# Moving the state product and the diagonal copies within the chunk loop of a hybrid RWKV-7 and attention trunk

## The edit

Four things are done. The product of the old state with the decayed a (lines 811 to 816) moves on PE from between the products `y4` and the transposes `tok2` to behind `y5`; it now closes the sum in `B_Z`, and the product of N with the values opens it. That second product moves ahead of the `bon` product. `dtt5` moves ahead of the `gate` products. The four copies of the diagonal blocks into `TIT` move from POOL to ACT, between the exponentials and `tok2`, and ACT copies `y5` before `z`.

```diff
@@ -600,10 +600,9 @@
         lev_act = Track("levels_act", ["y0", "y1", "y2", "y3"])
         lev_dve = Track("levels_dve", ["mtc", "i", "x0", "tt", "ti", "i0", "tt0", "i1", "tt1", "i2", "tt2", "i3", "tt3"])
         lev_pool = Track("levels_pool", ["x"])
-        inv_pe = Track("inverse_pe", ["p1_0", "p1_1", "p2_0", "p2_1", "tok1", "tok3", "y4", "tok2", "dtt4", "dt4", "z",
-                                      "y5", "dtt5"])
-        inv_act = Track("inverse_act", ["tok1", "tok3", "half", "y4", "tok2", "z", "y5"])
-        inv_pool = Track("inverse_pool", ["full"])
+        inv_pe = Track("inverse_pe", ["p1_0", "p1_1", "p2_0", "p2_1", "tok1", "tok3", "y4", "tok2", "dtt4", "dt4", "y5",
+                                      "z", "dtt5"])
+        inv_act = Track("inverse_act", ["tok1", "tok3", "half", "y4", "full", "tok2", "y5", "z"])
         inv_dve = Track("inverse_dve", ["m0", "m1", "n0", "n1", "t4", "tt4_0", "tt4_1", "tt5"])
         st_pe = Track("state_pe", ["u", "o"])
         sums_pe = Track("state_sums_pe", ["s"])
@@ -808,12 +807,6 @@
                     for h in range(8):
                         m = MM(block_bank(B_H, 32)[q1, h], MTRB[q0, h, 0, q1], TIC[q0, h], start=True, stop=True)
                 inv_pe.done(m, "y4")
-                if state:
-                    st_dve.wait(t, c, "s2_1")
-                else:
-                    t.wait_ge(state_zero, 1)
-                for p in range(4):
-                    MM(bank(B_Z)[:, p], ARBK[:, s, A_, p], SP_[:, p], start=(p == 0), stop=False, skip_group_check=True)
                 inv_act.wait(t, n, "tok1")
                 to_tokens("tok2")
                 inv_act.wait(t, n, "y4")
@@ -827,33 +820,37 @@
                 for h in range(8):
                     m = MM(block_bank(B_H, 32)[q1, 8 + h], TTC[q1, h], YLC[q1, h], start=True, stop=True)
                 inv_pe.done(m, "dt4")
+                inv_act.wait(t, n, "tok3")
+                for h in range(8):
+                    MM(PS[:, B_Z, RH * h:RH * h + RH], NTRK[:, h, 0], TOK[:, 2, RH * h:RH * h + RH],
+                       start=(h == 0), stop=False, skip_group_check=True)
             if prep:
                 prep_dve.wait(t, e, "kkn")
                 prep_pool.wait(t, e, "rk2")
                 prep_pe.done(MM(bank(B_PREP), blk, T7[:, :], start=True, stop=True), "bon")
             if inv:
-                inv_act.wait(t, n, "tok3")
-                for h in range(8):
-                    m = MM(PS[:, B_Z, RH * h:RH * h + RH], NTRK[:, h, 0], TOK[:, 2, RH * h:RH * h + RH],
-                           start=False, stop=True, skip_group_check=True)
-                inv_pe.done(m, "z")
                 inv_act.wait(t, n, "half")
                 inv_dve.wait(t, n, "tt4_1")
                 for h in range(8):
                     m = MM(block_bank(B_H, RH)[low, h], MTRB[top, h, 0, low], TI5[top, h], start=True, stop=True)
                 inv_pe.done(m, "y5")
+                if state:
+                    st_dve.wait(t, c, "s2_1")
+                else:
+                    t.wait_ge(state_zero, 1)
+                for p in range(4):
+                    m = MM(bank(B_Z)[:, p], ARBK[:, s, A_, p], SP_[:, p], start=False, stop=True, skip_group_check=True)
+                inv_pe.done(m, "z")
+                inv_act.wait(t, n, "y5")
+                for h in range(8):
+                    m = MM(block_bank(B_H, RH)[top, h], Y5[low, h], TIT[low, h, low], start=True, stop=True)
+                inv_pe.done(m, "dtt5")
             if state:
                 out_dve.wait(t, c, "m1")
                 for p in range(4):
                     m = MM(bank(B_OUT)[:, p], LOR[:, 2, p * P:(p + 1) * P], GL[:, c * P:c * P + P],
                            start=True, stop=True)
                 out_pe.done(m, "gate")
-            if inv:
-                inv_act.wait(t, n, "y5")
-                inv_pool.wait(t, n, "full")
-                for h in range(8):
-                    m = MM(block_bank(B_H, RH)[top, h], Y5[low, h], TIT[low, h, low], start=True, stop=True)
-                inv_pe.done(m, "dtt5")
 
         def body_act(act, n):
 
@@ -929,15 +926,21 @@
                 prep_act.wait(act, e, "e1")
                 prep_act.done(A(T3[:, :], T3[:, :], ACT.Exp, scale=KAPPA), "e2")
             if inv:
+                lev_dve.wait(act, n, "tt3")
+                if state:
+                    st_pe.wait(act, c, "u")
+                for q in range(4):
+                    m = nc.scalar.copy(TIT[quarter(q), :, quarter(q)], TTC[quarter(q)])
+                inv_act.done(m, "full")
                 tokens("tok2")
             if prep:
                 prep_dve.wait(act, e, "end")
                 prep_act.done(A(GS[:, e % 2], GSR[:, :], ACT.Exp, scale=-KAPPA), "g")
             if inv:
+                inv_pe.wait(act, n, "y5")
+                inv_act.done(nc.scalar.copy(Y5[RH:P], block_bank(B_H, RH)[RH:P]), "y5")
                 inv_pe.wait(act, n, "z")
                 inv_act.done(nc.scalar.copy(ZZ[:, :], PS[:, B_Z]), "z")
-                inv_pe.wait(act, n, "y5")
-                inv_act.done(nc.scalar.copy(Y5[RH:P], block_bank(B_H, RH)[RH:P]), "y5")
 
         def body_dve(dve, n):
 
@@ -1119,18 +1122,6 @@
                 prep_pool.done(TT(T7[:, :], T0[:, :], part(e, 0), ALU.mult), "rk")
                 prep_pool.wait(pool, e, "rk")
                 prep_pool.done(TT(T7[:, :], T7[:, :], vb(V_RK), ALU.mult), "rk2")
-            if inv:
-                lev_dve.wait(pool, n, "tt3")
-                if state:
-                    st_pe.wait(pool, c, "u")
-                if prep:
-                    prep_pool.wait(pool, e, "rk2")
-                else:
-                    lev_pool.wait(pool, n, "x")
-                for q in range(4):
-                    m = nc.gpsimd.tensor_copy(TIT[quarter(q), :, quarter(q)], TTC[quarter(q)])
-                inv_pool.done(m, "full")
-                inv_pool.wait(pool, n, "full")
             if state:
                 out_dve.wait(pool, c, "m1")
                 out_pool.done(TT(part(c, 4), part(c, 4), vb(V_LW), ALU.mult), "m2")
```

## What the kernel has to compute

```python
def rwkv7_scan(r, w, k, v, a, b):
    ...
    def step(state, inp):
        r_t, w_t, k_t, v_t, a_t, b_t = inp
        sa = jnp.einsum("bhvk,bhk->bhv", state, a_t)
        state = (state * w_t[:, :, None, :] + sa[..., None] * b_t[:, :, None, :]
                 + v_t[..., None] * k_t[:, :, None, :])
        return state, jnp.einsum("bhvk,bhk->bhv", state, r_t)
    ...

def conv_rwkv_mixer(h, ...):
    proj = h @ w_in
    ...                       # gated depthwise convolution -> y_a
    out = rwkv7_scan(r_h, hs(decay), k_h, v_h, -kk, kk * a_h)
    ...                       # group norm, bonus, gate -> y_b
    return jnp.concatenate([y_a, y_b], axis=-1) @ w_out

def reference(x, ...):
    for layer in range(2):    # layer 0: conv_rwkv_mixer, layer 1: swa_sink_mixer
        x = x + mixer(rms_norm(x, norm_mix[layer]), ...)
        x = x + squared_relu_mlp(rms_norm(x, norm_mlp[layer]), mlp_up[layer], mlp_down[layer])
    return x
```

## Where the time went without the edit

| | |
|---|---|
| median of 3 runs | 2560.15 us (2558.34 to 2563.2) |
| the profiled execution | 2563.2 us, span 2560.1 us |
| busy in the span | PE 2438.1, DVE 1062.8, ACT 638.8, POOL 231.6 us |
| the stretch of the chunk loop, 342 to 644 us | PE 277.57, DVE 214.66, ACT 116.22, POOL 62.04 us busy in 302 us, granted clock 0.91 |
| one chunk of it, 440 to 478 us | PE 35.50, DVE 30.96, ACT 16.77, POOL 8.04 us busy in 38 us, granted clock 1.00 |

### One profiled run, no edit

How to read it: one execution, slowest core, us unless ns; L and a number is a source line. 1 busy time by engine, 2 the same in 40 slices (tenths; PEclk the granted TensorE clock), 3 DMA queues, 4 the chain that set the end, 5 groups by cost and what they waited for, 6 DMA issues and landing times.

```text
span 2560.1 us, 39002 instructions
## 1 busy us (share of the span) xinstructions
PE 2438.1 (95%) x16722; PEld 1990.7 (78%) x16722; DVE 1062.8 (42%) x1286; ACT 638.8 (25%) x970; POOL 231.6 (9%) x180
## 2 busy tenths in 40 slices
PE   6999979999899999999999999788999999999999
PEld 5888867777778888888888788446788888888887
DVE  3344478784333333333333432773333333333332
ACT  4011034432222211211121222563222112111212
POOL 0000022211140000000000400332300000000000
PEclk7999989996899999999999999999999999999999
DMA  3221100001111111111111121000111111111112
GB/s 111 66 87 44 30 2 4 3 3 51 38 37 56 43 49 49 49 49 49 42 57 41 44 55 36 1 0 27 39 53 47 49 49 49 49 45 45 56 43 82
DMA packets 166329, 110.81 MB, mean 43 GB/s; under 512 B 3583, under 2 KB 163669, under 8 KB 166229
## 3 DMA queue, kind: packets, MB, share of 16 engines
q1 hardware_dynamic: 163756, 100.39, 13.0%
q0 software_dynamic: 2416, 8.91, 1.1%
q10 hardware_dynamic: 56, 0.01, 0.0%
HBM read 102.49 MB, written 6.29 MB: 42 GB/s over the span
## 4 chain that ended last, share of the span: by engine, by line
PE 89%; DVE 7%; issue 2%; ACT 1%; DMA 0%; SPq 0%; DVEq 0%; POOL 0%; ACTq 0%
PE ps L263 70%; PE ps L308 7%; PE ps L663 2%; PE ps L685 1%; PE ps L1362 1%; DVE probs L1390 1%; DVE softmax_stats L1395 1%; PE ps L1176 1%; PE ps L1331 1%; PE ps L694 1%; DVE probs_t_b L1423 0%; DVE diag_x L981 0%; PE ps L816 0%; DVE stage L1700 0%; PE ps L809 0%
## 5 line engine op out<-in xcount | busy, mean ns | idle before, releaser
L263 PE MATMUL ps<-h_hi,w_hi 128*128 128x512 f32 x1856 | 579.3, 394 | 23.1 <-DVE h_lo L1707 10.1
L263 PE MATMUL ps<-h_lo,w_hi 128*128 128x512 f32 x1856 | 576.1, 392 | 0.0
L263 PE MATMUL ps<-h_hi,w_lo 128*128 128x512 f32 x1856 | 575.2, 391 | 0.0
L224 ACT CAST w_hi<-w_raw 128x1024 fp32r<-128x1024 f32 x180 | 189.4, 1052 | 950.8 <-PE ps L263 845.2
L263 PEld LDWEIGHTS ps<-h_hi,w_hi 128*128 128x128 f32 x1856 | 348.3, 189 | 97.9 <-issue 14.8
L263 PEld LDWEIGHTS ps<-h_hi,w_lo 128*128 128x128 f32 x1856 | 351.1, 189 | 73.9
L263 PEld LDWEIGHTS ps<-h_lo,w_hi 128*128 128x128 f32 x1856 | 351.1, 189 | 73.8
L476 DVE TENSOR_TENSOR residual<-residual,ps 128x1024 f32<-128x1024 f32 x128 | 156.1, 1220 | 340.5 <-PE ps L263 277.5
L228 DVE TENSOR_TENSOR w_lo<-w_raw,w_hi 128x1024 fp32r<-128x1024 f32 x180 | 219.5, 1219 | 99.1 <-ACT w_hi L224 99.1
L263 PE MATMUL ps<-mlp_hi,w_hi 128*128 128x512 f32 x768 | 237.0, 390 | 0.0
L263 PE MATMUL ps<-mlp_lo,w_hi 128*128 128x512 f32 x768 | 236.5, 389 | 0.0
(11 more groups left out here) (251 smaller groups left out, 2251.4 us busy)
## 6 DMA issues: line engine op xcount, KB each, us to landing
w_raw<-in_mlp_up SPq DMA_DIRECT2D x64, 512.0 KB, 3.9
w_raw<-in_mlp_down SPq DMA_DIRECT2D x64, 512.0 KB, 3.3
w_raw<-in_w_in_ab SPq DMA_DIRECT2D x26, 512.0 KB, 3.8
w_raw<-in_w_qkv SPq DMA_DIRECT2D x10, 512.0 KB, 3.8
x_in_tile<-in_x POOLq DMA_DIRECT2D x8, 512.0 KB, 4.3
w_raw<-in_w_out_ab SPq DMA_DIRECT2D x8, 512.0 KB, 3.6
w_raw<-in_w_o SPq DMA_DIRECT2D x8, 512.0 KB, 3.5
out<-out_chunk SPq DMA_DIRECT2D x8, 512.0 KB, 3.2
```

Of the source, the lines that this page charges most:

```text
L224: nc.scalar.copy(WH[:, slot], WR[:, slot]).then_inc(w_hi, 1)
L263: m = nc.tensor.matmul(acc(a_slot, half), ww, xx[:, k, half * HALF:(half + 1) * HALF], start=first, stop=last)
```

## Timing with the edit

Slower: a run takes 1.6% more time than it did.

The changed kernel takes 2605.31 us (median of 4 runs, 2592.68 to 2610.88) against 2561.68 us before (4 runs): 1.0158 times the time before, 95% interval 1.0114 to 1.0204. It is slower by about 44 us. The profiled execution took 2603.31 us with a span of 2599.9 us.

A forecast was written before the change was run, and what follows sets the result against it. VectorE was taken to set each tail's end, with PE the limit behind its idle stretches. Six middle chunks at 0.93 us (5.6) plus 2 us for first and last made 7.6, taken as 7: 2553.1 us, range 2548.5 to 2558.5.

The forecast's parts named there:

- VectorE sets the end of each tail: Chunk tail: VectorE waits 1.87 us for `dt4`, then runs without a stop to line 1096; PE idles 0.48 us before `u`.
- the move lets it start earlier: Behind `y4`: taking the state product from ahead of `dt4` starts VectorE's run about 1.1 us earlier.
- 0.48 + 0.17 + 0.28 = 0.93 us: PE's idle before `u`, line 742 and line 685 goes, in each of six middle chunks: 5.6 us in all.
- The rival that was named: ScalarE copies `y5` about 1 us late, delaying `dtt5`, `gate` and the next diagonal products: about 2566 us; no separate chance given.
- the 0.4 us of slack: Tail: `y5` copied by about 476.7 us, while PE finishes the moved state product, which `dtt5` must follow, at about 477.1 us.
- The forecast of 2566 us on that side: Whole kernel's time if ScalarE reaches `y5` about 1 us late behind the diagonal copies; no separate chance given.
- The change removes no work from PE: Chunk tail: the state product, about 1.1 us, only moves from ahead of `dt4` to behind `y5`.

## Looking back

### Why the prediction was wrong

**The main cause.** The change made TensorE lose its clock in most chunks of the loop. The granted clock over the chunk loop (342 to 644 us) went from 0.91 to 0.78: in a typical chunk it fell to 0.50, which is 1.2 instead of 2.4 GHz, at the 32x32 products of `dtt4` and `dt4` or the product of N behind them, and stayed there for 20 to 24 us, while TensorE was busy without a gap. Such a body takes 44.4 to 47.0 us instead of 35.9. Time before was 2561.68 us, after 2605.31 us, ratio 1.0158 (1.0114 to 1.0204). Two steps of the change do it together. The first takes 1.1 us of 128x128 products (the state product) out of a long run of small ones; moved alone, it cost 0.72%. The second puts the 64x64 products `dtt5` between the state product and the gate products, which keeps the low clock from ending after about 10 us; with this step alone undone, the changed kernel was down from 1.58% to 0.72% over the kernel before. In the profiles of the two kernels where the state and gate products stand next to each other, 8 of 11 falls between 360 and 615 us were over in 10.2 us or less; in the two with `dtt5` between them and nothing added, 1 of 10 was. That the clock and the place behind `y4` matter, and not the order of waits, is shown by four useless 128x128 products put where the state product had been: the changed kernel then took 2566 us instead of 2605, with 0.92 for the clock in the loop, in spite of the added work. The same four products put behind `y5` instead left it at 2584.55 us.

The runs one by one agree with the clock as the cause of practically the whole loss. The kernel before alone lay between 2542.94 us, at 0.982 over the whole run, and 2577.69 us, at 0.965, about 2.0 us for each 0.001 of the clock; that line, carried on to the changed kernel's 0.952, gives an estimate of 2603 us, and it took 2605.31. A gain of some 5 us from shorter waits is too small to be told in this comparison.

**What was right.** The prediction said that VectorE sets the end of each tail because it waits for `dt4`; that the move lets it start earlier; and that PE would lose 0.48 + 0.17 + 0.28 = 0.93 us of idle time per chunk. In the one body of the profile that kept its clock all through, these three waits are gone, and it took 35.22 us against 35.91 before, a gain of 0.69 us; VectorE's wait there was 1.08 us instead of 1.87, so it started 0.79 us earlier and not the 1.1 us of the product. Five more bodies at full clock, in the three other kernels with the state product moved and nothing added, took 34.87 to 35.97 us, so the gain is there but its size varies. Where the clock stayed up, this mechanism held, at about three quarters of the forecast size.

**The rival that was named.** ScalarE, it was feared, would be late with `y5` because of the block copies. It was not: in that body it finished the copy 0.5 us before PE was done with the moved state product (505.85 against 506.32 us), close to the 0.4 us of slack that was forecast. The forecast of 2566 us on that side gave this path a cost that it did not have; the time went to the other side for another reason. With the state product put back and the rest of the change kept, PE did wait 0.67 us for that copy in each middle chunk, and that kernel took 2563.3 us, no different from before (ratio 1.0005, 0.9968 to 1.0042). So the worry was sound for another kernel than this one.

**The step that failed.** Every term of the sum was a duration at a granted clock of 1.00, taken between 449 and 483 us, and the sum started from "The change removes no work from PE", with PE's pace taken to stay. The clock was not a term; it was put at nothing without a reason, and it made the loss of 44 us. The profile before had the warning: the loop stood at 0.91 on average, not at 1.00, and from 579.5 to 603.4 us it was at 0.50. It fell there in the state product itself, line 816, with gaps of 1.25 and 0.73 us shortly before (the chunk that the prediction was read from had 1.03 and 0.44 us in the same places, though it called TensorE's tail free of gaps):

```profile
578.20 1.06 PE L809 MATMUL ps<-diag_inv,mt_rb 32*32 32x32 f32 x31 [0.73 <-issue]
579.19 1.78 PE L816 MATMUL ps<-state_in,a_r_b_k_dec 128*128 128x128 f32 x8
```

So the clock could be lost there even with the full products in place, and the change took out the only full products between `y4` and `dt4` but for the transposes. A gain of 0.69 us in a chunk stands against a loss of about 9.7 us (45.65 us, the mean of five bodies, less 35.9) whenever the clock falls, so one more fall in every 14 chunks would have eaten it; it fell in five of six.

The Trainium skill, "TensorE: Matmul & The Clock Gate", section "What's actually happening", has a clock with two states, 1.2 and 2.4 GHz, set by how busy the engine has been recently. The trace agrees on the two states: 0.50 and 1.00. The busy time of PE's row did not bring the upper one back, though: the clock stayed low for over 20 us while PE was busy 4.00 us in every 4. The same page, section "A second HAM failure mode: psum-queue depth-cycling", tells of another kernel in which small idle times between groups of products make the clock swing back and forth. The trace agrees with that as far as gaps of 0.40 to 1.27 us stood before the falls, but gaps of 1.38 and 0.84 us (537 to 543 us, before) did not bring it down.

**What stays open.** Whether the size of the products or the idle gaps between them decides. Small products in the freed place did not hold the clock (2632.71 us), but they brought gaps of 1.24 and 1.49 us with them, which go together with the loading of instructions (last section). That full products next to each other bring the clock back rests on orders and lengths of falls; why they do isn't shown. Why a few chunks keep their clock with the same instructions isn't shown either. The runs of one kernel spread with their granted clock, but in which chunks a short and a long run of one kernel differ isn't shown.

### What to carry to other kernels

Where a loop of small products runs TensorE near its limit, read the granted clock by stretches of a few microseconds before pricing a reorder: if it already falls in some iteration, the order of the products is itself a term of the sum, and it can be worth more than ten times the waits that one removes. Be wary of taking full-size products out of a run of small ones, and try full-size products next to each other where the clock has to come back; in this kernel both mattered. Compare the granted clock of whole runs, and not of one profile, as it differs from run to run. To tell a lost clock from a lengthened chain, put products that nothing reads into the place: if added work makes the kernel faster and the granted clock rises, it was the clock.

### What was unexpected of the hardware

In the chunk shown, the granted clock fell to 0.50 after PE had been idle for no more than 1.27 us at a time (448.4 to 449.6 us) and stayed there for 23.9 us with PE busy without a gap. Four useless products of 128x128x128 in float32, 1.1 us in each chunk, made the whole kernel 39 us faster where the state product had been (2605 to 2566 us). The time of one and the same program followed the clock of the run over 35 us (2542.94 to 2577.69 us). TensorE also stood idle for up to 2.67 us at a time between products of 32x32 without a wait that the profile shows, in all of these kernels, in most chunks at the last levels and at `y4`. The times of the DMA packets give the likely reason: its next instructions had not come. In the nine traces there are 111 such idle times of 0.4 us or more between 355 and 600 us, and in every one TensorE resumed 2.2 to 2.9 us after the start, and 1.2 to 1.6 us after the end, of a 16 KB transfer on the queue of kind "instruction" (the 1.27 us from 448.4 to 449.6 us: transfer from 446.91 to 448.13 us). Many other such transfers passed without an idle time, and no run changed the number of instructions alone, so this rests on the match in time.
